# Loading a mixer's constants and first buffers during the projection that feeds it

**Trace summary.** How to read it: one execution, slowest core, us unless ns; L and a number is a source line. 1 busy time by engine, 2 the same in 40 slices (tenths; PEclk the granted TensorE clock), 3 DMA queues, 4 the chain that set the end, 5 groups by cost and what they waited for, 6 DMA issues and landing times. The chain is left out here.

```text
span 2913.9 us, 61117 instructions; the slowest of 8 cores (2881.3 to 2913.9 us)
## 1 busy us (share of the span) xinstructions
PE 2424.5 (83%) x27494; PEld 2034.7 (70%) x27494; DVE 1409.5 (48%) x2417; ACT 608.9 (21%) x1028; POOL 418.1 (14%) x369
## 2 busy tenths in 40 slices
PE   5228999999873988988989986799889749999997
PEld 2118999999872888888888886799889734444443
DVE  6761677777533555555555563210021574444443
ACT  0031222122232434344344431000000110000001
POOL 0000000000001422322323321000000013322331
PEclk9668999999996999999999997899989879999998
DMA  9613676666553010010010001669958539999995
GB/s 315 215 52 101 233 246 246 245 247 247 191 162 94 25 45 29 18 45 29 18 45 29 18 7 49 213 218 293 302 187 294 181 97 340 339 339 338 338 342 200
DMA packets 105508, 507.92 MB, mean 174 GB/s; under 512 B 21024, under 2 KB 30496, under 8 KB 57376
## 3 DMA queue, kind: packets, MB, share of 16 engines
q1 hardware_dynamic: 74720, 317.75, 32.7%
q0 software_dynamic: 23040, 167.78, 16.8%
q10 hardware_dynamic: 7488, 18.48, 1.6%
HBM read 482.47 MB, written 21.50 MB: 173 GB/s over the span
## 5 line engine op out<-in xcount | busy, mean ns | idle before, releaser
L130 PE MATMUL kvr_ps<-h_hi,kvr_w_hi 128*128 128x320 f32 (+1 forms) x1280 | 309.2, 307 | 40.9 <-DVE kvr_w_lo L119 40.5
L2009 DVE CUSTOM_DVE_ANT_0 e_prod<-e_u,e_h_ps 128x1024 f32<-128x1024 f32 x160 | 195.4, 1221 | 278.2 <-DMA e_u<-in_u_tab,e_ids 264.3
L130 PE MATMUL kvr_ps<-h_lo,kvr_w_hi 128*128 128x320 f32 (+1 forms) x1280 | 305.7, 304 | 0.0
L130 PE MATMUL kvr_ps<-h_hi,kvr_w_lo 128*128 128x320 f32 (+1 forms) x1280 | 305.6, 304 | 0.0
L142 DVE CUSTOM_DVE_ANT_0 kvr_prod<-kvr_ada,cond_rows 128x2048 f32<-128x2048 f32 x128 | 292.9, 2288 | 2.2
L1940 PE MATMUL e_o_ps<-e_v,e_act 128*80 128x512 f32 x640 | 288.2, 593 | 0.5 <-DVE e_act L2000 0.5
L130 PEld LDWEIGHTS kvr_ps<-h_hi,kvr_w_hi 128*128 128x128 f32 x1280 | 221.6, 190 | 49.4 <-issue 29.9
L1071 POOL TENSOR_TENSOR r_m_l<-r_m,r_masks 128x1024 f32<-128x1024 f32 x80 | 167.5, 2109 | 432.4 <-ACT r_m L871 242.8
L130 PEld LDWEIGHTS kvr_ps<-h_hi,kvr_w_lo 128*128 128x128 f32 x1280 | 222.5, 190 | 0.0
L130 PEld LDWEIGHTS kvr_ps<-h_lo,kvr_w_hi 128*128 128x128 f32 x1280 | 222.4, 190 | 0.0
L119 DVE TENSOR_TENSOR kvr_w_lo<-kvr_w_raw,kvr_w_hi 128x1024 fp32r<-128x1024 f32 x96 | 117.4, 1223 | 195.7 <-ACT kvr_w_hi L115 195.7
(11 more groups left out here) (322 smaller groups left out, 4098.4 us busy)
## 6 DMA issues: line engine op xcount, KB each, us to landing
own_w<-in_w_own SPq DMA_DIRECT2D x114, 1024.0 KB, 6.0
kvr_ada<-in_w_ada_rows SPq DMA_DIRECT2D x64, 1024.0 KB, 6.6
kvr_w_raw<-in_w_kvr SPq DMA_DIRECT2D x96, 512.0 KB, 7.2
m_rows<-in_w_ada_rows SPq DMA_DIRECT2D x20, 1024.0 KB, 19.1
s_kv<-kvr_out ACTq DMA_DIRECT2D x32, 416.0 KB, 2.4
r_kv<-s_kv SPq DMA_DIRECT2D x32, 416.0 KB, 4.2
m_ada<-in_w_ada_early SPq DMA_DIRECT2D x12, 1024.0 KB, 20.6
x_in<-in_x SPq DMA_DIRECT2D x16, 320.0 KB, 7.6
```

Of the source, the lines that this page charges most:

```text
L130: last = pe.matmul(out[:, bank, 0:t1 - t0], w, x[:, slot * UK + k, t0:t1], start=(slot == 0 and k == 0 and n == 0), stop=(slot == 1 and k ...
L2009: dve.tensor_tensor_reduce(prod[:], u[:, t % SLOTS, half * HALF_D:(half + 1) * HALF_D], h_ps[:, half, :], 1.0, 0.0, ALU.mult, ALU.add, sco ...
```

**Starting point.**

| | us |
|---|---|
| time, median of 3 runs | 2908.69 |
| profiled execution, own time | 2915.62 |
| span of its slowest core (core 3) | 2913.9 |
| spans of the 8 cores | 2881.3 to 2913.9 |

**Reference program.**

```python
h = _rmsnorm(x, norm1_g) * (1 + sc1) + sh1
(u_b, u_c, u_x, r, k, v, wd_f, wd_b, ad_f, ad_b, gd, gate_a, gate_b) = jnp.split(h @ w_in, cuts, axis=-1)
y_b, S_fin = _rwkv7(r, k, v, (wd_f, wd_b), (ad_f, ad_b), gd, S0, ...)

# _rwkv7, per direction d
w_log = -jax.nn.softplus(-(w0[d] + jnp.tanh(wd[d]) @ w_up[d])) - 0.5
decay = heads(jnp.exp(-jnp.exp(w_log)))
a = heads(jax.nn.sigmoid(a0[d] + ad[d] @ a_up[d]))
kd = kh * (1 + (a - 1) * k_a.reshape(H_B, HEAD_DIM))
o, S_fin = _wkv_scan(rh, decay, kd, vh, -kk, kk * a, S0[:, d], reverse=(d == 1))
```

**Modification.** A new object, `MixerInputs`, holds the mixer's constants, its low-rank inputs and its group buffers; it is allocated before the projections and lives through both. In `kvr` SyncE issues the 16 constant loads ahead of the first weights; VectorE masks the low-rank inputs at the start of round 4 (`make`); SyncE issues the ten loads of the first group ahead of round 10's weights. The order of the tiles in `kvr` becomes r0, r1, then all of k and v, then r2 to r15. In the mixer the constant loads, the masking and the loads of group 0 are gone; its `ready` counts three memsets, and the waits for loaded buffers begin with group 1.

```diff
--- before.py
+++ after.py
...
@@ -106,7 +106,7 @@
         if r:
             sync.wait_ge(self.lo_done, 2 * r + slot - 1)
-        sync.dma_start(self.raw[:, slot, :], self.dram[2 * r + slot]).then_inc(self.loaded[slot], 16)
+        sync.dma_start(self.raw[:, slot, :], self.dram[2 * self.order[r] + slot]).then_inc(self.loaded[slot], 16)
     def split_hi(self, act, r, slot):
         act.wait_ge(self.loaded[slot], 16 * r + 16)
@@ -337,13 +337,16 @@
             (bank, backward(own, own + OWN_S), slice(n + T_PROMPT, n + T_PROMPT + OWN_S)))
-def project(nc, io, name, dram, tiles, x_hi, x_lo, late=None):
+FIRST_GROUP_AT = 10
+
+
+def project(nc, io, name, dram, tiles, x_hi, x_lo, order, late=None, mi=None):
     with ExitStack() as ctx:
         sem = lambda n: nc.alloc_semaphore(name + n)
-        ws = WeightStream(nc, ctx, name + "_w", dram)
+        ws = WeightStream(nc, ctx, name + "_w", dram, order)
         ps = ctx.enter_context(nc.psum_tensor(name + "_ps", [P, 2, 2, 512], F32))
         out = ctx.enter_context(nc.sbuf_tensor(name + "_out", [P, 2, NV], F32))
         copied, stored = sem("_copied"), [sem(f"_stored{s}") for s in range(2)]
@@ -363,7 +366,13 @@
         def _(sync):
             if late:
                 sync.dma_start(bias[:], io["b_ada"]).then_inc(bias_loaded, 16)
+            if mi:
+                mi.load_constants(sync, io)
             for r in range(N):
+                if mi and r == FIRST_GROUP_AT:
+                    for s in range(2):
+                        sync.wait_ge(stored[s], 16 * 3 * PAIRS // 2)
+                    mi.load_first_group(sync, io)
                 for slot in range(2):
                     ws.load(sync, r, slot)
                 for m in range(2 * r, min(2 * r + 2, N_LATE)) if late else ():
@@ -371,6 +380,8 @@
                         sync.wait_ge(tile_done, 2 * (m - SLOTS + 1))
                     sync.dma_start(ada[:, m % SLOTS, :], io["w_ada_rows"][MOD_EARLY - MOD_PE + m]
                                    ).then_inc(ada_loaded[m % SLOTS], 16)
+            if mi:
+                sync.wait_ge(mi.group_loaded, 16 * 5 * PAIRS)
         @block.tensor
         def _(pe):
@@ -411,6 +422,8 @@
             for slot in range(2):
                 ws.split_lo(dve, 0, slot)
             for r in range(N):
+                if mi and r == 4:
+                    mi.make(dve)
                 for slot in range(2):
                     if r + 1 < N:
                         ws.split_lo(dve, r + 1, slot)
@@ -456,7 +469,66 @@
     return tuple(c for c in (2 * s, 2 * s + 1) if c < NCH)
-def rwkv(nc, io, s_stored):
+class MixerInputs:
+
+    CONSTS = 16
+
+    def __init__(self, nc, ctx):
+        sb = lambda name, *shape: ctx.enter_context(nc.sbuf_tensor("r_" + name, [P, *shape], F32))
+        self.masks, self.causal = sb("masks", LEVELS_DONE + 1, TOK), sb("causal", 2, TOK)
+        self.ident, self.eye64 = sb("ident", P), sb("eye64", TOK)
+        self.lm, self.head_ones, self.par = sb("lm", 2 * TOK), sb("head_ones", P), sb("par", NJ, 4)
+        self.sel_p, self.sel_own = sb("sel_p", 2 * OWN_P), sb("sel_own", OWN_S)
+        self.ends, self.stays, self.eps = sb("ends", 4), sb("stays", 4), sb("eps", 1)
+        self.low = sb("low", 2, 2, NV)
+        self.r_in, self.kv, self.up = sb("r_in", PAIRS, N_OUT), sb("kv", PAIRS, 2, NV), sb("up", PAIRS, 4, P)
+        self.st = sb("st", 2, PAIRS, 2, HEAD)
+        self.const_loaded, self.low_done, self.made = (nc.alloc_semaphore("mi_" + n) for n in ("const", "low", "made"))
+        self.group_loaded = nc.alloc_semaphore("mi_group")
+
+    def load_constants(self, sync, io):
+
+        half = lambda f: slice(f * TOK, (f + 1) * TOK)
+        const = lambda dst, src: sync.dma_start(dst, src).then_inc(self.const_loaded, 16)
+        const(self.kv[:, 0], io["dirs"])
+        const(self.low[:].rearrange("p k d t -> p (k d) t"), io["lora"].rearrange("n p t -> p n t"))
+        for dst, src in ((self.ident, "ident"), (self.head_ones, "r_head_ones"), (self.par, "r_par"), (self.ends, "ends"),
+                         (self.stays, "stays")):
+            const(dst[:], io[src])
+        const(self.sel_p[:], io["sel"][:, 2 * OWN_S:])
+        const(self.sel_own[half(0)], io["sel"][0:TOK, OWN_S:2 * OWN_S])
+        const(self.sel_own[half(1)], io["sel"][0:TOK, 0:OWN_S])
+        for f in range(2):
+            const(self.causal[half(f)], io["r_causal"][0:TOK, :, 0:TOK])
+            const(self.eye64[half(f)], io["ident"][0:TOK, 0:TOK])
+            const(self.masks[half(f)], io["r_masks"][0:TOK, 0:LEVELS_DONE + 1, 0:TOK])
+
+    MADE = 6
+
+    def make(self, dve):
+
+        dirs, low = self.kv[:, 0], self.low
+        dve.wait_ge(self.const_loaded, 16 * self.CONSTS)
+        for k in range(2):
+            dve.tensor_tensor(low[:, k], low[:, k], dirs, ALU.mult).then_inc(self.low_done, 1)
+        dve.wait_ge(self.low_done, 2)
+        for k in range(2):
+            dve.tensor_copy(low[LORA:LORA + 1, k], dirs[LORA:LORA + 1]).then_inc(self.made, 1)
+        dve.tensor_scalar(self.par[:, :, 2:3], self.par[:, :, 1:2], -1.0, 1.0, ALU.mult, ALU.add).then_inc(self.made, 1)
+        dve.memset(self.eps[:], KK_EPS).then_inc(self.made, 1)
+        dve.tensor_scalar(self.lm[:, 0:TOK], self.causal[:, 1], -0.5, None, ALU.add).then_inc(self.made, 1)
+        dve.tensor_scalar(self.lm[:, TOK:], self.causal[:, 0], -1.0, 0.5, ALU.mult, ALU.add).then_inc(self.made, 1)
+
+    def load_first_group(self, sync, io):
+
+        sync.wait_ge(self.made, self.MADE)
+        for p in range(PAIRS):
+            for dst, src in ((self.kv[:, p, 0], io["kv"][2 * p]), (self.kv[:, p, 1], io["kv"][2 * p + 1]), (self.r_in[:, p], io["r"][p]),
+                             (self.up[:, p], io["w_low"][p]), (self.st[:, 0, p], io["state"][p])):
+                sync.dma_start(dst, src).then_inc(self.group_loaded, 16)
+
+
+def rwkv(nc, io, mi, s_stored):
     W = UNITS * HEAD
     with ExitStack() as ctx:
...
@@ -552,7 +618,8 @@
         def decay_low_pe(pe, i, n):
             if n == 0:
-                pe.wait_ge(k_loaded, 16 * 3 * PAIRS * (i + 1))
+                if i:
+                    pe.wait_ge(k_loaded, 16 * 3 * PAIRS * i)
                 if i >= 2:
                     pe.wait_ge(sel_in, i - 1)
                 if i:
...
@@ -1004,7 +1072,7 @@
         def finish_carry_dve(dve, i):
             for p in range(PAIRS):
                 if p == 0:
-                    dve.wait_ge(st_loaded[i % 2], 16 * PAIRS * (i // 2 + 1))
+                    dve.wait_ge(st_loaded[i % 2], 16 * PAIRS * ((i + 1) // 2))
                 last = dve.tensor_scalar(s_hat[:, 0, p, :], st[:, i % 2, p, 0, :], e_h[:, i % 2, p, 0:1], None, ALU.mult)
             last.then_inc(s_first, 1)
             dve.wait_ge(ro_out, i + 1)
...
@@ -1170,20 +1235,9 @@
         @block.vector
         def _(dve):
-            dve.wait_ge(const_loaded, 16 * CONSTS)
-            dirs, lora = b_t[:], em[:].rearrange("p a c m t -> p (a c m t)").rearrange("p (n t) -> p n t", n=4)
-            for k in range(2):
-                dve.tensor_tensor(low[:, k], lora[:, 2 * k:2 * k + 2, :], dirs, ALU.mult).then_inc(low_done, 1)
-            dve.wait_ge(low_done, 2)
-            for k in range(2):
-                dve.tensor_copy(low[LORA:LORA + 1, k], dirs[LORA:LORA + 1]).then_inc(ready, 1)
-            dve.tensor_scalar(par[:, :, 2:3], par[:, :, 1:2], -1.0, 1.0, ALU.mult, ALU.add).then_inc(ready, 1)
-            dve.memset(eps[:], KK_EPS).then_inc(ready, 1)
             dve.memset(m[:], 0.0).then_inc(ready, 1)
             dve.memset(c_q[:], 1.0).then_inc(ready, 1)
             dve.memset(sg[half(1), NS - 1], 0.0).then_inc(ready, 1)
-            dve.tensor_scalar(lm[:, 0:TOK], causal[:, 1], -0.5, None, ALU.add).then_inc(ready, 1)
-            dve.tensor_scalar(lm[:, TOK:], causal[:, 0], -1.0, 0.5, ALU.mult, ALU.add).then_inc(ready, 1)
             dve.wait_ge(ready, READY)
             for k in range(len(PREP_STEPS)):
                 prepare_dve(dve, k, 0)
...
@@ -1225,25 +1278,6 @@
         @block.sync
         def _(sync):
-            count = [0]
-
-            def const(dst, src):
-                count[0] += 1
-                sync.dma_start(dst, src).then_inc(const_loaded, 16)
-
-            const(b_t[:], io["dirs"])
-            const(em[:].rearrange("p a c m t -> p (a c m t)").rearrange("p (n t) -> p n t", n=4), io["lora"].rearrange("n p t -> p n t"))
-            for dst, src in ((ident[:], "ident"), (head_ones[:], "r_head_ones"), (par[:], "r_par"), (ends[:], "ends"), (stays[:], "stays")):
-                const(dst, io[src])
-            const(sel_p[:], io["sel"][:, 2 * OWN_S:])
-            const(sel_own[half(0)], io["sel"][0:TOK, OWN_S:2 * OWN_S])
-            const(sel_own[half(1)], io["sel"][0:TOK, 0:OWN_S])
-            for f in range(2):
-                const(causal[half(f)], io["r_causal"][0:TOK, :, 0:TOK])
-                const(eye64[half(f)], io["ident"][0:TOK, 0:TOK])
```

(44 more changed lines are left out.)

**After the run.** The edit hardly moved the run time (+0.28%).

| | before | after |
|---|---|---|
| time, median us | 2908.69 | 2917.43 |
| ratio, 95% interval | | 1.0028 [1.0017, 1.0039] |
| span of core 3, profiled us | 2913.9 | 2911.9 |
| mean span of the 8 cores, profiled us | 2897.8 | 2905.1 |

A loss of 0.3%, beyond its interval.

The account below looks back on a forecast made before the run. The prediction took the gain at the hand-over to lie on the path, since every engine waits there, and the projection's start to be set by transfers: 2908.7 - 22 + 12 + 12 + 6 = 2917 us, between 2900 and 2927.

Parts of the forecast that it names:

- The hand-over: Between the projection's last product and the mixer's first: TensorE's 28.02 us idle shrinks, giving back about 22 us.
- The constants: Start of the projection: 16 loads queued on SyncE ahead of the first weights, issued about 12 us later; 12 us lost.
- The two r tiles at the front: Rounds 0 and 1 of the projection: half the products at a pace set by transfers; net about 12 us lost.
- The masking and the first group's loads: During the projection: masking mostly fits DVE's idle time, loads ahead of round 10's weights stall TensorE perhaps 5; together 6 us.
- the clock: Start of the 32 long rounds: a faster clock, counted within the 12 us net loss of the reordering; some 3 us.

**Why the prediction was right.**

The main cause of the outcome: what the mixer's start gives up, the projection pays for, and a little more. The hand-over shrank by 19.8 us (25.8 to 6.0 us of idle TensorE, mean of eight cores), while the first product of the projection came 10.9 us later and the projection itself took 16.7 us longer: 7.8 us net in one profiled execution of each, against 8.7 us between the medians (2908.69 to 2917.43 us, ratio 1.0028 [1.0017, 1.0039]). The rest of the program took 2010.9 and 2010.5 us. With the constants moved out of the way of the first weights, the first group's loads at the end of the projection and the old order of tiles, all else of the change kept, the kernel ran at a ratio of 0.9952 [0.9915, 0.999] to before.

Point by point:

- The hand-over was to give back 22 us. It gave 19.8. The mechanism is right: only the end of the phase and three memsets are left (1.55, 0.08 and 0.27 us). On core 3, from which the size was read, it gave exactly 22.0 us (28.02 to 5.98 us of idle TensorE), but that gap was the longest of eight; their mean was 25.8.
- The constants, issued ahead of the first weights in the same SyncE queue, were to cost 12 us. They cost 10.9: the first weights were issued 9 to 12 us later. What the term left out is that this is not issue time alone. Issued in a wait of SyncE instead, the constants let the first product come as early as before, but with the two short rounds in front round 2's weights came late and TensorE stood 12.88 us on core 3; of some 11 us only 3.9 were gained in one profiled execution and 0.5 in the mean span over many. With long rounds in front more of the cost is hidden: the mean spans fell by 5.9 us on four cores of another chip and by 9.2 us with the first group's loads at the end (single profiled executions gave 8.9 and 2.7). There TensorE was busy for all of its first 28 us on core 3 with the DMA engines at a share of 1.01. How the 11 us divide between issue and bytes stays open.
- The two r tiles at the front were to cost 12 us, since the transfers and not the products set the pace there. The mechanism is shown: round 2's weights were issued 24.6 us after round 0's in place of 25.0, and TensorE did 108 products, most of them shorter ones, in its first 28 us where it had done 181. The size was put too high: 5 to 8 us. The prediction let the long rounds start 28 us late and took off 13.4 us for two short rounds less at the end and some 3 for the clock. Measured, the two short rounds took 3.3 us less than the two long ones that had stood there (23.4 and 26.7 us), and the end 9.4 us more: 6.1 us. Putting the order back, with the first group's loads at the end of the projection, gave 5.1 us between the mean spans; between two single profiles it gave 11.6 us, of which 8.2 lie in the rounds that the order touches.
- The masking and the first group's loads were to cost 6 us together, 5 of them for the loads, a figure that the prediction does not work out. In the profiled executions they cost more: the masking about 2.3 us and the loads 8.2 us of the projection. Moved to its end, the loads make the hand-over 1.3 us longer, so that 6.7 us are gained; the mean spans over many executions differ by 3.7 us only. Ahead of round 10's weights SyncE spent 6.8 us on issuing them, TensorE waited 8.81 us on core 3, and its granted clock was 0.50 for the next 5 us.

So the path is right in every term, but that the sum came so near (8 us forecast, 7.8 measured) is in part luck, as errors of the terms cancel: the gain of the hand-over was put 2 us too high, the cost of the constants 1 us and that of the order 4 to 7 us too high, and the loads with the masking 4.5 us too low by the profiled executions.

The Trainium skill, "DMA: Bandwidth & Descriptors", section "Issuing engines are not separate DMA queues", says that the time on a sequencer to start a DMA is usually small beside the DMA itself. For one load the trace agrees: the low-rank inputs took 0.43 us to start and 10.9 us from issue to landing. But 16 starts in a row took 12.1 us on core 3 (280.22 to 292.31), most of them for constants of 2 to 96 KB, and the first weights stood behind them all. Its other sentence, that transfers started by different engines run on the same 16 DMA engines and interleave, no run here tests, since SyncE started all these loads; that the engines were nearly full when the starts were hidden is measured (28 us at 305 GB/s and a DMA share of 0.95, with round 2's weights late).

**What to carry to other kernels.**

A load moved from the head of one phase to the head of the one before it only changes the place where everything waits: it must go behind the first transfers that the products need, at a place where TensorE has long work to cover it. In an in-order queue ask of each load what stands behind it; here the ten loads cost 8.2 us of the projection ahead of one round's weights, and 1.3 us of a longer hand-over after the last weights (one profiled execution of each). And a sum that fits does not prove its terms: read each one on its own stretch, and over more than one execution. Before short rounds are put at the front of a loop, look whether the transfers pace its first rounds, since then a short round saves little: here two of them took 23.4 us where two long ones had taken 26.7.

**What the hardware showed.**

- The granted clock makes short waits dearer. After 8.81 us without products TensorE ran at 0.50 for 5 us (two products of 320 columns took 0.73 us there and 0.46 at 1.00); after 3.08 us behind the masking it resumed at 1.00 and 1.3 us later fell, to a mean of 0.54 over 3 us (375 to 378); through two short rounds with waits of 1.8 to 2.9 us it averaged 0.62 over 28 us, where unbroken products gave 0.93.
- The same 16 issues took SyncE 12 us at the head of its queue and 18 us behind transfers in flight.
